# Retention's gate projection as seven block products in place of eight

### Which function is being tuned?

```python
# x: (1, 512, 1024) float32; 2 layers; layer 0 mixes by windowed attention, layer 1 by retention; each ends in a conv MLP
def retention(h, w_in, w_o):                    # h = rmsnorm(x, norm1_g[1])
    q, k, v, g = jnp.split(h @ w_in, [1024, 2048, 4096], axis=-1)     # w_in: (1024, 6144)
    ...                                         # rotary on q and k; 4 heads, q and k of 256, v and g of 512 columns a head
    def step(state, inp):                       # chunks of 64 positions
        qi, ki, vi = inp
        s = jnp.einsum('bhqd,bhkd->bhqk', qi, ki) * intra
        o = jnp.einsum('bhqk,bhkv->bhqv', s, vi) + jnp.einsum('bhqd,bhdv->bhqv', qi, state) * q_dec
        ...
    o = o * lax.rsqrt(jnp.mean(o * o, axis=-1, keepdims=True) + EPS)  # over the 512 columns of a head
    return (jax.nn.silu(g) * o) @ w_o           # w_o: (2048, 1024)
```

### What was edited?

A gate unit is seen as a 2 x 2 block matrix of weights (two column tiles by two halves of the inputs), the hidden state as 2 x 2 blocks (two halves of the inputs by two halves of the 512 positions). The product of the two is formed from seven products of blocks, each of four weight tiles by three passes of 256 columns, in place of eight. Four sums of blocks of the hidden state are formed once, in the first head. The sums of blocks of the weights are formed in the raw slot, for each unit: the quarter at 2 gets the quarter at 3 added, by a transfer inside SBUF that GpSimd issues and that adds, before the unit is split; later two more such transfers and one subtraction on VectorE form three further sums, which are split again by quarters while TensorE works on the first products. The products are gathered in PSUM and in the buffer `sg` by copies on ScalarE and additions on VectorE.

The buffers: four sums of quarters of the hidden state (in two parts each) are added, and the head output takes over the space of the scores' parts.

```diff
-        o_hi = sb("o_hi", [P, RV_T, S], F32R, scope=ret)
-        o_lo = sb("o_lo", [P, RV_T, S], F32R, scope=ret)
+        tT_hi = sb("tT_hi", [P, 4, KT // 2, HALF], F32R, scope=ret)
+        tT_lo = sb("tT_lo", [P, 4, KT // 2, HALF], F32R, scope=ret)
+        o_hi, o_lo = p_hi, p_lo
...
```

```diff
+            def load_after_gates(src, pair, s, h):
+                sp.wait_ge(mlo_ok, 3 * gate_unit(h, s) + 3)
+                sp.dma_start(raw[:, s, :], src).then_inc(w_loaded[s], 16)
 
...
-            for j in range(2, 4):
-                for s in range(2):
-                    load(w_ret[2 * j + s], PAIR_RET + j, s, UW)
+            for s in range(2):
+                load(w_ret[4 + s], PAIR_RET + 2, s, UW)
+            for s in range(2):
+                load_after_gates(w_ret[6 + s], PAIR_RET + 3, s, 0)
             with sp.Fori(0, R_HEADS - 1) as h:
                 for i in range(4):
                     for s in range(2):
-                        load(rows(w_ret, 8 * h + 2 * (4 + i) + s), PAIR_RET + 4 * h + 4 + i, s, UW)
+                        w_unit = rows(w_ret, 8 * h + 2 * (4 + i) + s)
+                        if i == 3:
+                            load_after_gates(w_unit, PAIR_RET + 4 * h + 4 + i, s, h + 1)
+                        else:
+                            load(w_unit, PAIR_RET + 4 * h + 4 + i, s, UW)
                         if i == 0 and s == 0:
                             spread(ROW_HEAD + h, 1)
             mlp(1, w_up1, w_dn1)
...
```

```diff
+            def split_summed(n, pair, s):
+                act.wait_ge(sum_in, 16 * (3 * n + 1))
+                split(pair, s, UW)
+
+            def mid_hi(n, s, i):
+                act.wait_ge(prod_done, 6 * n + i + 1)
+                if i < 2:
+                    act.wait_ge(sum_in, 16 * (3 * n + i + 2))
+                else:
+                    act.wait_ge(sum_ok, n + 1)
+                nc.scalar.activation(w_hi[:, s, quad(i)], raw[:, s, quad(i)], ACT.Copy).then_inc(mhi_ok, 1)
+
+            def copy_c11(n, c, bank):
+                act.wait_ge(prod_done, 6 * n + 2)
+                nc.scalar.activation(c[:, 0, 0:HALF], ps[:, bank, HALF:S], ACT.Copy).then_inc(ac_ok, 1)
+
+            def copy_lower(n, c, bank):
+                act.wait_ge(prod_done, 6 * n + 4)
+                nc.scalar.activation(c[:, 1, :], ps[:, bank + 1, :], ACT.Copy).then_inc(ac_ok, 1)
+
+            def copy_c12(n, c, bank):
+                act.wait_ge(prod_done, 6 * n + 5)
+                nc.scalar.activation(c[:, 0, HALF:S], ps[:, bank, 0:HALF], ACT.Copy).then_inc(ac_ok, 1)
+
+            def turned_hi(f, src):
+                act.wait_ge(tf_ok, f + 1)
+                nc.scalar.activation(tT_hi[:, (T1, T3, T2, T4)[f], :, :].rearrange("p k s -> p (k s)"), src,
+                                     ACT.Copy).then_inc(thi_ok, 1)
+
...
+                split_summed(n0, pv + 1, 0)
                 act.wait_ge(w_used, 2 * pv + 2)
                 for t in range(PT):
                     nc.scalar.activation(v_hi[:, t, :], ps[:, 4 + t, :], ACT.Copy,
                                          scale=rcol[:, 0, t:t + 1]).then_inc(vhi_ok, 1)
-                split(pv + 1, 1, UW)
-                for t in range(PT):
+                split_summed(n1, pv + 1, 1)
+
+                def probs_hi(t):
                     w = S - t * P
                     act.wait_ge(pf_ok, 4 * h + t + 1)
                     nc.scalar.activation(p_hi[:, t, 0:w], pf[:, t % 2, 0:w], ACT.Copy).then_inc(phi_ok, 1)
+
+                probs_hi(0)
+                probs_hi(1)
+                mid_hi(n0, 0, 0)
+                copy_c11(n0, c0, 4)
+                probs_hi(2)
+                mid_hi(n0, 0, 1)
+                probs_hi(3)
+                mid_hi(n0, 0, 2)
+                copy_lower(n0, c0, 4)
+                copy_c12(n0, c0, 4)
                 for m in range(2):
                     gate(h, m)
                 split(pv + 2, 0, UW)
                 for m in range(RV_T):
                     act.wait_ge(o_done, 4 * h + m + 1)
                     square(SQ_HEAD + 4 * h, m, ps[:, m, :])
-                gate(h, 2)
+                mid_hi(n1, 1, 0)
+                copy_c11(n1, c1, 6)
+                mid_hi(n1, 1, 1)
+                mid_hi(n1, 1, 2)
+                copy_lower(n1, c1, 6)
                 if final:
+                    copy_c12(n1, c1, 6)
                     broadcast_out(1, bank=5)
                     for m in range(2):
                         out_hi(h, m)
+                    gate(h, 2)
                     gate(h, 3)
                     for m in range(2, RV_T):
                         out_hi(h, m)
                     split(pv + 2, 1, UW)
                 else:
+                    copy_c12(n1, c1, 6)
                     root_out(ROW_HEAD + h, bank=5)
+                    gate(h, 2)
                     split(pv + 2, 1, UW)
                     gate(h, 3)
...
```

```diff
+            def third_sum(n, s):
+                dve.wait_ge(sum_in, 16 * (3 * n + 2))
+                nc.vector.tensor_tensor(raw[:, s, quad(2)], raw[:, s, quad(0)], raw[:, s, quad(3)],
+                                        ALU.subtract).then_inc(sum_ok, 1)
+
+            def mid_lo(n, s, i):
+                dve.wait_ge(mhi_ok, 3 * n + i + 1)
+                nc.vector.tensor_tensor(w_lo[:, s, quad(i)], raw[:, s, quad(i)], w_hi[:, s, quad(i)].bitcast(F32),
+                                        ALU.subtract).then_inc(mlo_ok, 1)
+
+            def add_c11(n, c, bank):
+                dve.wait_ge(ac_ok, 3 * n + 1)
+                nc.vector.tensor_tensor(c[:, 0, 0:HALF], ps[:, bank, 0:HALF], c[:, 0, 0:HALF],
+                                        ALU.add).then_inc(cd_ok, 1)
+
+            def add_c12(n, c, bank):
+                dve.wait_ge(ac_ok, 3 * n + 3)
+                dve.wait_ge(prod_done, 6 * n + 6)
+                nc.vector.tensor_tensor(c[:, 0, HALF:S], ps[:, bank + 1, HALF:S], c[:, 0, HALF:S],
+                                        ALU.add).then_inc(cd_ok, 1)
+
+            def sub_lower(n, pair, s, c, bank):
+                dve.wait_ge(w_used, 2 * pair + s + 1)
+                low = c[:, 1, :].rearrange("p (a s) -> p a s", s=HALF)
+                nc.vector.scalar_tensor_tensor(low, ps[:, bank, 0:HALF].unsqueeze(1).to_broadcast([P, 2, HALF]), -1.0,
+                                               low, ALU.mult, ALU.subtract).then_inc(cd_ok, 1)
+
+            def turned(f):
+                if f == 0:
+                    dve.wait_ge(ngain_ok, 1)
+                    for k in range(KT // 2):
+                        last = nc.vector.tensor_scalar(pf_half(k), x[:, k, HALF:S], gain[:, NORM_R, k:k + 1], None,
+                                                       ALU.mult)
+                    last.then_inc(ngain_ok, 1)
+                    dve.wait_ge(ngain_ok, 2)
+                elif f == 2:
+                    dve.wait_ge(tlo_ok, 1)
+                    dve.wait_ge(tf_ok, 2)
+                elif f == 3:
+                    dve.wait_ge(tf_ok, 3)
+                dst = t_f32(f).rearrange("p (k s) -> p k s", s=HALF)
+                for k in range(KT // 2):
+                    k1 = k + KT // 2
+                    if f == 0:
+                        last = nc.vector.scalar_tensor_tensor(dst[:, k, :], x[:, k, 0:HALF], gain[:, NORM_R, k:k + 1],
+                                                              pf_half(k), ALU.mult, ALU.subtract)
+                    elif f == 1:
+                        last = nc.vector.scalar_tensor_tensor(dst[:, k, :], x[:, k1, HALF:S],
+                                                              gain[:, NORM_R, k1:k1 + 1], pf_half(k), ALU.mult,
+                                                              ALU.subtract)
+...
+                last.then_inc(tf_ok, 1)
+
...
                 split(pv + 1, 0, UW)
+                third_sum(n0, 0)
                 for t in range(PT):
                     dve.wait_ge(vhi_ok, 4 * h + t + 1)
                     nc.vector.scalar_tensor_tensor(v_lo[:, t, :], ps[:, 4 + t, :], rcol[:, 0, t:t + 1],
                                                    v_hi[:, t, :].bitcast(F32), ALU.mult,
                                                    ALU.subtract).then_inc(vlo_ok, 1)
-                split(pv + 1, 1, UW)
 
                 def p_lo_part(t):
                     dve.wait_ge(phi_ok, 4 * h + t + 1)
                     nc.vector.tensor_tensor(p_lo[:, t, 0:S - t * P], pf[:, t % 2, 0:S - t * P],
                                             p_hi[:, t, 0:S - t * P].bitcast(F32), ALU.subtract).then_inc(plo_ok, 1)
 
-                for t in range(PT):
+                def p_part(t):
                     if t >= 2:
-                        p_lo_part(t - 2)
                         dve.wait_ge(plo_ok, 4 * h + t - 1)
                     dve.wait_ge(rs_done, 4 * h + t + 1)
                     nc.vector.tensor_tensor(pf[:, t % 2, 0:S - t * P], ps[:, t, 0:S - t * P],
```

(226 more changed lines are left out.)

### What does the profiler show before the change?

How to read it: one execution, slowest core, us unless ns; L and a number is a source line. 1 busy time by engine, 2 the same in 40 slices (tenths; PEclk the granted TensorE clock), 3 DMA queues, 4 the chain that set the end, 5 groups by cost and what they waited for, 6 DMA issues and landing times.

```text
span 1261.0 us, 15536 instructions
## 1 busy us (share of the span) xinstructions
PE 1256.3 (100%) x5831; PEld 1037.7 (82%) x5831; DVE 723.1 (57%) x929; ACT 464.9 (37%) x655; POOL 151.8 (12%) x138
## 2 busy tenths in 40 slices
PE   9999999999999999999999999999999999999999
PEld 8777888888888888888888888888888888888887
DVE  6776686666663333546535634744786667763222
ACT  6664454444442222232232223233454444442120
POOL 3751400000000011403102202201000000000000
PEclk9999999999999999999999999999999999999999
DMA  6202222222222224321312221221232222222222
GB/s 245 68 34 92 84 101 100 100 100 100 100 69 92 92 91 155 127 78 72 127 67 75 100 100 67 109 83 52 101 109 100 100 100 90 84 77 98 103 91 89
DMA packets 22030, 120.44 MB, mean 96 GB/s; under 512 B 2692, under 2 KB 3976, under 8 KB 11240
## 3 DMA queue, kind: packets, MB, share of 16 engines
q1 hardware_dynamic: 21048, 117.61, 26.8%
q10 hardware_dynamic: 720, 1.97, 0.4%
q0 software_dynamic: 224, 0.35, 0.1%
HBM read 117.81 MB, written 2.11 MB: 95 GB/s over the span
## 4 chain that ended last, share of the span: by engine, by line
PE 98%; DVE 1%; DMA 0%; POOL 0%; ACT 0%; issue 0%; DVEq 0%
PE ps L1355 32%; PE ps L1357 32%; PE ps L1356 32%; PE ps L1408 1%; PE ps L1505 1%; PE ps L1492 1%; PE ps L1483 1%; DVE w_lo L681 0%; DMA gain_x<-in_x_first 0%; PE ps L1466 0%; PE ps L1372 0%; DVE mx L803 0%; POOL qs L1245 0%; DVE qss L775 0%; PE ps L1394 0%; PE ps L1456 0%
## 5 line engine op out<-in xcount | busy, mean ns | idle before, releaser
L1355 PE MATMUL ps<-h_hi,w_hi 128*128 128x512 f32 x960 | 375.9, 392 | 0.0
L1357 PE MATMUL ps<-h_hi,w_lo 128*128 128x512 f32 x960 | 374.1, 390 | 0.0
L1356 PE MATMUL ps<-h_lo,w_hi 128*128 128x512 f32 x960 | 374.1, 390 | 0.0
L681 DVE TENSOR_TENSOR w_lo<-raw,w_hi 128x2048 fp32r<-128x2048 f32 (+1 forms) x115 | 244.4, 2125 | 143.2 <-ACT w_hi L364 143.2
L364 ACT ACTIVATE w_hi<-raw 128x2048 fp32r<-128x2048 f32 (+1 forms) x115 | 202.6, 1761 | 189.2 <-PE ps L1357 189.2
L1357 PEld LDWEIGHTS ps<-h_hi,w_lo 128*128 128x128 f32 x960 | 180.3, 188 | 37.6
L1355 PEld LDWEIGHTS ps<-h_hi,w_hi 128*128 128x128 f32 x960 | 180.4, 188 | 37.2
L1356 PEld LDWEIGHTS ps<-h_lo,w_hi 128*128 128x128 f32 x960 | 180.4, 188 | 36.4
L1356 PE MATMUL ps<-g_lo,w_hi 128*128 128x512 f32 x352 | 137.1, 390 | 0.0
L1355 PE MATMUL ps<-g_hi,w_hi 128*128 128x512 f32 x352 | 137.1, 390 | 0.0
L1357 PE MATMUL ps<-g_hi,w_lo 128*128 128x512 f32 x352 | 137.1, 390 | 0.0
(11 more groups left out here) (185 smaller groups left out, 1453.4 us busy)
## 6 DMA issues: line engine op xcount, KB each, us to landing
raw<-in_w_up SPq DMA_DIRECT2D x44, 1024.0 KB, 4.8
raw<-in_w_ret SPq DMA_DIRECT2D x32, 1024.0 KB, 4.8
raw<-in_w_dn SPq DMA_DIRECT2D x32, 704.0 KB, 4.0
raw<-in_w_ao SPq DMA_DIRECT2D x4, 1024.0 KB, 4.9
raw<-in_w_q SPq DMA_DIRECT2D x3, 1024.0 KB, 5.1
gain_x<-in_xT SPq DMA_DIRECT2D x7, 256.0 KB, 4.8
out<-gain_x SPq DMA_DIRECT2D x7, 256.0 KB, 5.3
rbc<-root_mem SPq DMA_DIRECT2D x6, 256.0 KB, 3.0
```

Of the source, the lines that this page charges most:

```text
L681: nc.vector.tensor_tensor(w_lo[:, s, 0:cols], raw[:, s, 0:cols], w_hi[:, s, 0:cols].bitcast(F32), ALU.subtract).then_inc(w_lo_ok, 1)
L1355: nc.tensor.matmul(dst, st[0], mv[0], start=start, stop=False)
L1356: nc.tensor.matmul(dst, st[0], mv[1], start=False, stop=False)
L1357: return nc.tensor.matmul(dst, st[1], mv[0], start=False, stop=stop)
```

### How fast was the old version?

| | before |
|---|---|
| time, median of 3 runs | 1263.24 us |
| span of the profiled execution | 1261.0 us |
| TensorE busy, matmuls | 1256.3 us (100%), 5831 |
| TensorE weight loads busy | 1037.7 us (82%) |
| VectorE busy | 723.1 us (57%) |
| ScalarE busy | 464.9 us (37%) |
| GpSimd busy | 151.8 us (12%) |
| VectorE low part of a unit of weights, x115 | 2125 ns mean |
| the chain that ended last | TensorE 98% |
| granted TensorE clock between 528 and 892 us (four heads) | 1.00 of full |

### What happened to the run time?

The edit cost 1.6% of the run time.

The changed kernel took 1283.47 us (median of 4 runs, 1283.28 to 1285.03), the kernel before 1263.31 us beside it: slower, ratio 1.0163 (95% interval 1.0148 to 1.0177), 20.2 us more. The direction was forecast, the size was not: 1265 us, at most 1271.

The account below looks back on a forecast made before the run. The prediction took TensorE, at full clock, to bound the kernel: -7.6 + 9 + 1 + 1.5 gave about +4 us, with the likeliest case put a little lower, at 1265 us, between 1257.5 and 1271; slower had chance 0.42.

Parts of the forecast that it names:

- -7.6 us for the products: TensorE's gate units: a unit falls from 10.9 us to 9.9 us, so eight units give about 7.6 us.
- +9 for three waits: Gate unit 1 of three heads: squares start two microseconds late, so TensorE waits about 3 us for the column sums in each.
- +1 for the last head: Last head: TensorE waits under 1 us, entered in the sum as 1 us.
- +1.5 for the roots: Root fetched later and row through memory behind two later weight loads: perhaps half a microsecond more a head.
- TensorE bounds the kernel: All four heads: TensorE sets the time, busy throughout at the full clock; the chain that ended last is 98% TensorE.
- The clock: All four heads: the full clock seen before was taken as given; the sum had no term for a lower clock.
- What the change adds on other engines fits behind the first gate unit of a head: Gate unit 0: added work on other engines fits behind it, where VectorE idled 4.2 us before; no loss counted.
- the mechanism named for the three heads: Gate unit 1: GpSimd first waits for an adding transfer of about 4 us, so squares start near 665, two microseconds late.

### Why the prediction had the direction and missed the size

**The main cause.** The forecast was 1265 us, from a sum of -7.6 us for the products, +9 for three waits, +1 for the last head and +1.5 for the roots, rounded down. Measured were 1283.5 us. The change takes 6.5 us of TensorE's work and puts 18.0 us of waits and, by the count in the trace, 8.7 us at the lower clock (1.2 GHz) in its place. Most of that comes of the adding transfers that form the weight sums: with them (and the one subtraction on VectorE) left out the kernel took 1267.5 us in place of 1283.5, against 1263.3 before. They cost 15.9 of the 20.2 us, less by their own length (most land in 3.3 us, 256 KB each) than because the queues of GpSimd and VectorE, which work in order, stood for them: GpSimd's sums of squares and v's low part on VectorE were behind.

**TensorE bounds the kernel, and seven products for eight save 7.6 us: right, a little high.** Matmuls of 256 columns started 0.120 us apart, not 0.118, and a gate unit fell from 10.94 to 10.13 us, 6.5 us in eight units.

**A wait of about 3 us for the column sums in each of three heads, because GpSimd adds the squares two microseconds late, when a transfer has landed, and TensorE arrives one earlier: right, in size and cause.** It was 3.4, 3.2 and 3.2 us, and in head 1 of the changed kernel the first sum of squares began 2.4 us late. With the first sum of squares issued ahead of GpSimd's wait for the transfer, all transfers kept, the three waits fell from 9.8 to 4.7 us, just what they are with no transfers at all, and the time from 1283.5 to 1275.8 us. So 1.7 us a head were the transfers'. The other 1.6 us are not: without the transfers TensorE reaches the wait of head 1 22.8 us after the start of the head's first gate unit, where it was 24.1 before, since the products are shorter; the first sum of squares begins 16.0 us after that start as before, and the operand is ready 0.6 us later, mostly because VectorE splits a quarter first.

**The clock: the term that was missing.** The sum took the full clock that the profile before shows in all heads as given. But there TensorE never stood. Now the clock fell to 1.2 GHz at each wait of 2.9 us or more, for some 3 to 6 us, and matmuls of 256 columns started 0.213 us apart in place of 0.120: 1.5 to 2.4 us more for each of five waits, 8.7 us, about half the wait itself. With extra matmuls put into the waits the clock stayed at 1.00, and the time fell from 1283.5 to 1279.2 us, 4.2 us, though TensorE was free no earlier. That the clock was paid for is shown; its whole 8.7 us are counted in one trace and not confirmed by the times.

**What the change adds on other engines fits behind the first gate unit of a head: wrong in the first head.** That was read from head 1. The first head alone also forms the sums of the hidden state, 12 us on VectorE. They put off the split of the first gate unit by 9 us, the transfer behind that split put off v's low part, and TensorE waited 4.6 us and paid 1.5 for the clock. With those sums left out the kernel took 1277.3 us, 6.1 less. Without the transfers the wait was gone as well, so it takes both.

**The last head waits under 1 us: wrong.** It waited 2.9 us ahead of the last output projection and paid 1.7 for the clock. The squares are not the reason, since the wait stayed at 2.9 us with no transfers and with the squares moved. Before, 21 long matmuls (4.8 us) stood between the row of roots and the projection; now 12 short ones (1.4 us), while ScalarE and VectorE need 4.3 us from the row to the two tiles that the projection begins with. With the row formed one product earlier, and VectorE's gathering put behind those tiles, the wait was 1.4 us, the clock stayed full behind it, and the time fell from 1275.8 to 1273.5 us.

**Half a microsecond a head for the root and for the row through memory: not there.** TensorE waited for neither in the trace. Why isn't shown; the wait for the column sums, just ahead, may have hidden them.

So the mechanism named for the three heads held, and the sum failed by what it put at nothing or too low: the clock behind the waits (put at nothing, 8.7 us by the count), the waits of the first head (put at nothing, 5.3 us) and the wait of the last (under 1 us, 2.9 measured). What stays open: 1.9 of the 22.1 us between the two profiled executions, and why filling the waits gave only 4.2 us in the median.

### What carries over to other kernels?

Where one engine is busy all the time, price a wait put into its queue with the clock behind it: here, by the count in the trace, a wait of about 3 us cost 4.6 to 5.8. A transfer that another engine must issue and then wait for belongs behind what that engine owes to the critical path: one move in GpSimd's queue, ahead of its wait, was worth 7.6 us. And when a product gets shorter, every wait that its length had covered moves nearer: look for the shortest cover, in the first and the last round of a loop as well as in the middle.

### What did the runs show of the hardware?

- The adding transfer inside SBUF: 0.86 us on GpSimd to issue, 3.3 us from issue to landing for 256 KB, the median of 24. The first transfer of a unit took up to 5.2 us, the other two nearly always 3.3. The Trainium skill, page "DMA: Bandwidth & Descriptors", section "Anatomy of one DMA — SWDGE (gpsimd) path", gives about 2.0 us plus bytes / 436e3 us for one transfer of GpSimd's; an estimate by it is 2.6 us, and the trace's 3.3 us decides.
- Waits of 1.4 to 1.7 us on TensorE left the granted clock at 1.00 (with the squares moved, without the transfers, and with the last row earlier), and those of 2.9 to 4.6 us came each with a stretch at 1.2 GHz in every kernel that had them.
- 84 matmuls of 256 columns take 10.1 us, 48 of 512 columns 10.9: half the columns cost 0.120 against 0.227 us, 53%, so an eighth less arithmetic was 7% less time.
